# Key and value projections moved into the filter stage of an eight-core backbone layer

## The chip, the cores and the metric

The program runs on 8 cores of one Trainium2 chip, all with the same instructions. Each core owns 256 of the 2048 tokens and works alone: what several cores need, each computes for itself. The metric is the device time of the slowest core in microseconds (us). In this text TensorE is the engine of the matmuls (PE in the profile), VectorE is DVE, ScalarE is ACT, GpSimd is POOL and SyncE is SP.

## The reference, cut to what matters

```python
m = silu(c) @ w_mod + b_mod                      # six modulation vectors; two more for the context
h  = modulate(rmsnorm(x,   norm_mix_pre), sh_mix, sc_mix)
hc = modulate(rmsnorm(ctx, norm_mix_pre), ctx_mod[0], ctx_mod[1])
q, k, v, hy, gl = split_proj(h @ w_in + b_in)    # 512, 512, 512, 3*512 and 2*1024 columns
k_c, v_c = split(hc @ w_in[:, 512:1536] + b_in[512:1536])
y_na = neighbourhood_attention(axial_rope(q), axial_rope(k), v, q, k_c, v_c, na_rpb)
k_circ = hyena_filter(2048, ...)                 # two sine layers, then taps * exp(-t*|decay|), over the sum of |k_circ|
y_hy = x0 * (long_conv(x1 * v_hy, k_circ) + ...) # x0, x1, v_hy: hy through a 3-wide convolution
x = x + g_mix * rmsnorm((sigmoid(gl) gates of y_na @ w_o_na and y_hy @ w_o_hy) @ w_out, ...)
x = x + g_ffn * rmsnorm(conv_ffn(modulate(rmsnorm(x)...)), ...)
```

## The kernel before, in words

The program is a row of phases, each a block of five hand-written instruction streams, one per engine. An engine runs its stream in order; a `wait_ge` on a semaphore is the only link between engines. There is no scheduler. A block ends when all five streams have ended.

`filter_phase` (0 to about 154 us) does four things. Two sine layers: matmuls L323, a chain of seven VectorE operations for each of four quarters, sines on ScalarE. The modulation of the mixing norm: 64 matmuls L312 over eight 1 MB pieces of `w_mod`. The Hyena filter in 32 tiles of 512 channels: a matmul (L336), an exponential on ScalarE (`decays`, L440), their product on VectorE (`kc`, L538), magnitudes on ScalarE (L446) which GpSimd adds up in `ksum` (L301), and a selection on VectorE that goes to DRAM. The norms: squares of all 2048 tokens in eight chunks of 128x2048 (L398, loaded by SP, added by VectorE in L522, the first by GpSimd), and squares of the core's own window (832 tokens) and context (256) in eight chunks (L402), reduced by matmuls L354 and L376, spread by L383. `ksum` is reduced at the end by L387.

`hyena_input_phase` and `hyena_phase` come next. Their code is left as it was, as is that of all phases from the attention on.

`local_phase` (511.8 to 727 us) normalises the window and the context (scale L1300 and L1305, high part L1225 on ScalarE, low part L1317 and L1320), and then runs 46 jobs over 32 weight chunks of 512 KB: 4 key jobs, 18 value jobs, 4 query jobs, 4 `x0` jobs, 16 gate jobs. Each product is three matmuls (`product`: high by high, high by low, low by high; L134 to L136) for each of 8 chunks of the contraction. `Ring` has four weight slots: SP loads (L1015), ScalarE makes the high part (`split_hi`, L1022), GpSimd the low part (`split_lo`, L1027). Beside the jobs runs the second part of the modulation: 64 pieces of `w_mod` of 256 KB, two per job for jobs 1 to 32, their DMAs issued by ScalarE (L1280) behind the evacuation of the job, and weighed on VectorE (L1334, L1337) in four buffers.

## Time and profile before

| | |
|---|---|
| time, median of 3 runs | 1155.64 us (1150.54 to 1156.8) |
| span of the profiled execution (core 3, the slowest) | 1148.6 us |
| spans of the eight cores | 1134.8 to 1148.6 us |
| median less span, the time that lies around it | 7.0 us |
| TensorE busy | 905.2 us (79%) |
| VectorE busy | 770.3 us (67%) |
| GpSimd busy | 495.0 us (43%) |
| ScalarE busy | 420.2 us (37%) |

The span is one execution; the time of a run also holds what lies before its first and after its last instruction. Busy times are sums over the whole program, while each phase has its own limit, so the phases are read one by one. The clock in the rows is the mean clock that TensorE was granted: 1.00 is 2.4 GHz, and half of it is the other level, 1.2 GHz.

### The profile page before, as it was taken

Reading aid. Unit: us, or ns where it says so; the run is one execution under the profiler, and the core shown is the slowest. Engines: PE = TensorE matmul, PEld = TensorE weight load, DVE = VectorE, ACT = ScalarE, POOL = GpSimd, SP = SyncE. Lnnn points to the kernel's source line nnn. Section 1 sums busy time; section 2 is a strip of 40 time slices with the busy share of each in tenths; the row PEclk is TensorE's granted clock in tenths of the full one; section 3 lists DMA queues with packets and bytes.
Section 4 is the critical chain, followed back from the end, with each engine's and each line's share of the span. In section 5 each row is a group of like instructions: output and inputs, shape, how many; then the busy total and the mean of one; then the engine's idle time right before and its main releaser. Section 6 shows DMA issues by size and latency. Waiting matters only on the chain. (4 is left out here: it accounts for less than half of the span.)

```text
span 1148.6 us, 13293 instructions; the slowest of 8 cores (1134.8 to 1148.6 us)
## 1 busy us (share of the span) xinstructions
PE 905.2 (79%) x5170; PEld 725.4 (63%) x5170; DVE 770.3 (67%) x910; ACT 420.2 (37%) x616; POOL 495.0 (43%) x236
## 2 busy tenths in 40 slices
PE   5668469999987765357989979389876769999895
PEld 1123137888863322137989979348765769999895
DVE  5769779895654999948256795647767258888102
ACT  0378543211112211005212344415543447666332
POOL 0136611010000777721311458613254729888583
PEclk9897859999997888667989999769988979999898
DMA  6975633110003100017456885102243416666461
GB/s 177 310 255 157 195 128 110 37 37 19 1 1 128 43 23 0 0 29 237 122 157 209 278 254 160 47 21 73 89 151 92 143 63 178 185 182 185 129 183 54
DMA packets 51367, 139.06 MB, mean 121 GB/s; under 512 B 6173, under 2 KB 10789, under 8 KB 49191
## 3 DMA queue, kind: packets, MB, share of 16 engines
q1 hardware_dynamic: 38375, 113.96, 32.7%
q10 hardware_dynamic: 12930, 24.27, 7.1%
q8 instruction: 41, 0.67, 0.2%
q14 instruction: 21, 0.17, 0.1%
HBM read 129.67 MB, written 5.77 MB: 118 GB/s over the span
## 5 line engine op out<-in xcount | busy, mean ns | idle before, releaser
L1027 POOL TENSOR_TENSOR ring_w_lo<-ring_w_raw,ring_w_hi 128x1024 fp32r<-128x1024 f32 x80 | 194.2, 2436 | 78.0 <-ACT ring_w_hi L1022 77.7
L1027 POOL TENSOR_TENSOR loc_w_lo<-loc_w_raw,loc_w_hi 128x1024 fp32r<-128x1024 f32 x32 | 80.4, 2521 | 129.0 <-ACT loc_w_hi L1022 128.8
L1022 ACT ACTIVATE ring_w_hi<-ring_w_raw 128x1024 fp32r<-128x1024 f32 x80 | 84.4, 1057 | 76.3 <-DMA ring_w_raw<-in_w_down 36.3
L134 PE MATMUL hyin_acc<-hyin_act_hi,hyin_w_hi 128*128 128x512 f32 x256 | 100.8, 394 | 10.3 <-DVE hyin_act_lo L695 10.3
L134 PE MATMUL up_acc<-ffn_hi,ring_w_hi 128*128 128x258 f32 x352 | 100.8, 286 | 7.1 <-DVE ffn_lo L2015 5.6
L135 PE MATMUL hyin_acc<-hyin_act_lo,hyin_w_hi 128*128 128x512 f32 x256 | 100.3, 392 | 0.0
L136 PE MATMUL hyin_acc<-hyin_act_hi,hyin_w_lo 128*128 128x512 f32 x256 | 100.2, 392 | 0.0
L136 PE MATMUL up_acc<-ffn_hi,ring_w_lo 128*128 128x258 f32 x352 | 99.3, 282 | 0.0
L135 PE MATMUL up_acc<-ffn_lo,ring_w_hi 128*128 128x258 f32 x352 | 99.2, 282 | 0.0
L134 PE MATMUL loc_acc<-loc_win_hi,loc_w_hi 128*128 128x260 f32 (+1 forms) x256 | 80.2, 313 | 15.7 <-POOL loc_w_lo L1027 9.8
L1337 DVE SCALAR_TENSOR_TENSOR loc_wm_and_sum<-loc_wm_and_sum,cond 128x512 f32<-128x512 f32 x56 | 62.7, 1119 | 39.5 <-DMA loc_wm_and_sum<-in_w_mod 35.7
L135 PE MATMUL loc_acc<-loc_win_lo,loc_w_hi 128*128 128x260 f32 (+1 forms) x256 | 78.8, 308 | 0.0
L136 PE MATMUL loc_acc<-loc_win_hi,loc_w_lo 128*128 128x260 f32 (+1 forms) x256 | 78.7, 307 | 0.0
L844 PE MATMUL hy_sums<-hy_kc,hy_dft 128*128 128x512 f32 x72 | 49.3, 850 | 30.4 <-DVE hy_spec_d L913 25.2
L134 PEld LDWEIGHTS up_acc<-ffn_hi,ring_w_hi 128*128 128x128 f32 x352 | 67.0, 190 | 8.2 <-issue 6.3
L1027 POOL TENSOR_TENSOR hyin_w_lo<-hyin_w_raw,hyin_w_hi 128x1024 fp32r<-128x1024 f32 x6 | 16.8, 2793 | 123.6 <-ACT hyin_w_hi L1022 123.6
L135 PEld LDWEIGHTS up_acc<-ffn_lo,ring_w_hi 128*128 128x128 f32 x352 | 67.4, 191 | 0.0
L136 PEld LDWEIGHTS up_acc<-ffn_hi,ring_w_lo 128*128 128x128 f32 x352 | 66.9, 190 | 0.0
L1022 ACT ACTIVATE loc_w_hi<-loc_w_raw 128x1024 fp32r<-128x1024 f32 x32 | 33.7, 1058 | 89.4 <-DMA loc_w_raw<-in_w_in 57.8
L301 POOL TENSOR_TENSOR filt_ksum<-filt_ksum,filt_kabs 128x512 f32<-128x512 f32 x32 | 46.5, 1453 | 44.5 <-ACT filt_kabs L446 42.4
L673 ACT ACTIVATE hyin_proj<-hyin_acc,vec 128x512 f32<-128x512 f32 x32 | 21.9, 690 | 118.8 <-PE hyin_acc L136 98.5
L134 PEld LDWEIGHTS hyin_acc<-hyin_act_hi,hyin_w_hi 128*128 128x128 f32 x256 | 48.3, 189 | 22.0 <-issue 9.6
(362 smaller groups left out, 2663.4 us busy)
## 6 DMA issues: line engine op xcount, KB each, us to landing
ring_w_raw<-in_w_up SPq DMA_DIRECT2D x44, 512.0 KB, 3.8
loc_w_raw<-in_w_in SPq DMA_DIRECT2D x32, 512.0 KB, 5.2
loc_wm_and_sum<-in_w_mod ACTq DMA_DIRECT2D x64, 256.0 KB, 4.4
ring_w_raw<-in_w_down SPq DMA_DIRECT2D x22, 512.0 KB, 3.7
filt_wm<-in_w_mod SPq DMA_DIRECT2D x8, 1024.0 KB, 19.5
filt_xs<-in_x SPq DMA_DIRECT2D x8, 1024.0 KB, 14.3
ring_w_raw<-in_w_merge SPq DMA_DIRECT2D x14, 512.0 KB, 3.7
u<-in_x SPq DMA_DIRECT2D x6, 1024.0 KB, 5.3
```

Of the source, the lines that this page charges most:

```text
L134: nc.tensor.matmul(out, w_hi, x_hi, start=first, stop=False)
L135: nc.tensor.matmul(out, w_hi, x_lo, start=False, stop=False)
L136: return nc.tensor.matmul(out, w_lo, x_hi, start=False, stop=last)
L301: nc.gpsimd.tensor_tensor(ksum[:, :], ksum[:, :], kabs[:, n % KABS, :], ALU.add).then_inc(ksum_done, 1)
L673: nc.scalar.activation(proj[:, at], acc[:, c % 2, at], ACT.Identity, bias=vec[:, VEC["b_in"] + U0 + c:VEC["b_in"] + U0 + c + 1]).then_inc( ...
L844: last = nc.tensor.matmul(sums[:, m % PAIRS, part, :], dft[:, r, part, :], src[:, r, :], start=True, stop=True)
L1022: self.nc.scalar.activation(self.hi[:, slot, :, :], self.raw[:, slot, :, :] if there is None else there, ACT.Copy).then_inc(self.hi_done, 1)
L1027: self.nc.gpsimd.tensor_tensor(self.lo[:, slot, :, :], self.raw[:, slot, :, :] if there is None else there, self.hi[:, slot, :, :].bitcast ...
L1337: nc.vector.scalar_tensor_tensor(out, wm[:, n % WM, :], core.cond[:, kk, 0:1], out, ALU.mult, ALU.add).then_inc(mod_step, 1)
```

## The change: what it does

`filter_phase` becomes `front_phase`. It also normalises window and context and projects keys and values, in 30 jobs s = 0 to 29: each of the four key chunks over two window halves and the context, and 2 x 9 value jobs. Jobs 0 to 3 run in step with the normalisation; from job 4 on each step s runs a projection, then filter tile s + 2. ScalarE evacuates a job and makes the decays of tile s + 3; at odd s it makes the magnitudes of both sides of one tile (1024 wide, one buffer: `KABS` is 1, it was 4), at even s a selection that VectorE did before, and in steps 5 to 20 it squares half a chunk of x (128x1024). ScalarE itself issues the load of the next half chunk, into two buffers, where SP issued loads before, into three. All additions of squares and of magnitudes are GpSimd's now. Keys, context keys and values are stored to DRAM by SP. The window's squares come ahead of the second sine layer in TensorE's stream. The phase ends as before, with the sums that the Hyena stages need.

`local_phase` becomes `query_phase`: query, `x0` and gate jobs alone (24 jobs, 24 weight chunks), on the 260 tokens that the core needs. The 64 pieces of `w_mod` go three to a job from job 0 on, issued ahead of the wait for the job. Keys and values are read back at the end.

```diff
-    GROUPS, PER = MOD1 * P // BANK, BANK // P
-    WM, XS, XL, KABS, LAG = 4, 3, 2, 4, 3
...
+        uses = ([("k", n, h) for n in range(2) for h in range(2)] + [("kx", 0, 0), ("kx", 1, 0)] + [("v", 0, t) for t in range(KEY_TILES)]
+                + [(kind, n, h) for n in (2, 3) for kind, h in (("k", 0), ("k", 1), ("kx", 0))] + [("v", 1, t) for t in range(KEY_TILES)])
+        use_of = {use: s for s, use in enumerate(uses)}
+        HEAD = 4
+        SQUARES = {s: s - 5 for s in range(5, 5 + 2 * KD)}
+        MEAN_AT, ROOT_AT, DIAG_AT, SPREAD_AT = 22, 23, 24, 26
...
-            for n in range(2 * N_T):
-                pool.wait_ge(kabs_done, n + 1)
-                pool.wait_ge(ksum_done, n + 1)
-                nc.gpsimd.tensor_tensor(ksum[:, :], ksum[:, :], kabs[:, n % KABS, :], ALU.add).then_inc(ksum_done, 1)
+            def add_squares(i):
+
+                at = ds(XH * (i % 2), XH)
+                pool.wait_ge(x_sq, i + 1)
+                if i >= 2:
+                    pool.wait_ge(x_used, i - 1)
+                    nc.gpsimd.tensor_tensor(xsum[:, at], xsum[:, at], xs[:, i % XS, :], ALU.add).then_inc(x_used, 1)
+                else:
+                    nc.gpsimd.tensor_copy(xsum[:, at], xs[:, i % XS, :]).then_inc(x_used, 1)
+
+            def add_magnitudes(t):
+
+                pool.wait_ge(kabs_done, t + 1)
+                pool.wait_ge(ksum_done, t + 1)
+                nc.gpsimd.tensor_tensor(ksum[:, :, :], ksum[:, :, :], kabs[:, t % KABS, :, :], ALU.add).then_inc(ksum_done, 1)
+            for s in range(len(uses)):
+                if s >= HEAD and s % 2 == 0:
+                    add_magnitudes(s // 2)
+                if s in (7, 8):
+                    ring.split_lo(pool, s - 3)
+                if s in (16, 17):
+                    ring.split_lo(pool, s - 10)
+                if s in SQUARES:
+                    add_squares(SQUARES[s])
+            add_magnitudes(N_T - 1)
...
-                if n >= 4:
-                    pe.wait_ge(kc_done, n - 3)
-                nc.tensor.matmul(ps_h[:, ds(BANK * (n % 4), BANK)], sines[:, s, ds(P * t, P)], w3[:, ds(D_HYENA * s, D_HYENA)],
+                if n >= TP:
+                    pe.wait_ge(kc_done, n - TP + 1)
+                nc.tensor.matmul(ps_s[:, n % TP, :], sines[:, s, ds(P * t, P)], w3[:, ds(D_HYENA * s, D_HYENA)],
...
                 modulation(c)
+                for k in range(2 * c, 2 * c + 2):
+                    local_squares(k)
-            for n in range(2 * N_T):
-                tile(n)
+            pe.wait_ge(ctx_copied, 1)
+            for kk in range(KD):
+                pe.wait_ge(act_lo_done, kk + 1)
+                for s in range(HEAD):
+                    if kk == 0 and s % 2 == 0:
+                        pe.wait_ge(ring.ready, s // 2 + 1)
+                    last = window_keys(s, kk)
+                    if kk == KD - 1:
+                        last.then_inc(mm_done, 1)
+            for s in range(HEAD, len(uses)):
+                kind, n, _h = uses[s]
+                if kind == "kx" and n == 0:
+                    pe.wait_ge(act_lo_done, 2 * KD)
+                if kind == "v":
+                    pe.wait_ge(ring.ready, chunk_of_v[n] + 2)
+                else:
+                    pe.wait_ge(ring.ready, chunk_of_k[n] + 1)
+                pe.wait_ge(evac, s - 3)
+                for kk in range(KD):
+                    last = values(s, kk) if kind == "v" else window_keys(s, kk) if kind == "k" else context_keys(s, kk)
+                last.then_inc(mm_done, 1)
+                tile(s + 2)
+                if s == MEAN_AT:
+
+                    pe.wait_ge(x_used, 2 * KD)
+                    pe.wait_ge(scaled, 2 * KD)
+                if s >= SPREAD_AT:
+                    g = s - SPREAD_AT
+                    pe.wait_ge(diag_done, PER * (g + 1))
+                    if g:
+                        pe.wait_ge(rs_copied, g)
+                    nc.tensor.matmul(ps_n[:, :], all_ones[:, :], diag[:, ds(BANK * g, BANK)], start=True, stop=True).then_inc(spread, 1)
...
+            def magnitudes(t):
+
+                act.wait_ge(kc_done, 2 * t + 2)
+                if t >= KABS:
+                    act.wait_ge(ksum_done, t - KABS + 2)
+                nc.scalar.activation(kabs[:, t % KABS, :, :], kc[:, t % 2, :, :], ACT.Abs).then_inc(kabs_done, 1)
...
+            def load_tokens(i):
+
+                if i >= XS:
+                    act.wait_ge(x_used, i - XS + 1)
+                act.dma_start(xs[:, i % XS, :], d["x"][i // 2][:, ds(XH * (i % 2), XH)]).then_inc(x_in[i % XS], 16)
+
+            def square(i):
+                act.wait_ge(x_in[i % XS], 16 * (i // XS) + 16)
+                nc.scalar.activation(xs[:, i % XS, :], xs[:, i % XS, :], ACT.Square).then_inc(x_sq, 1)
+
...
-            for n in range(2 * N_T + LAG):
-                if n < 2 * N_T:
-                    decays(n)
-                if n >= LAG:
-                    magnitudes(n - LAG)
...
+            for s in range(len(uses)):
+                if s >= HEAD and s + 3 < 2 * N_T:
+                    decays(s + 3)
+                evacuate(s)
+                if s in (3, 5):
+                    partners(s // 2 - 1)
+                if s in (7, 8):
+                    ring.split_hi(act, s - 3)
+                if s in (16, 17):
+                    ring.split_hi(act, s - 10)
...
+                if s >= HEAD and s % 2 == 0:
+                    select(s // 2)
+                if s >= HEAD + 1 and s % 2 == 1:
+                    magnitudes((s - 1) // 2)
+                if s >= HEAD + 2 and s % 2 == 0:
+                    store(s // 2 - 1)
+                if s in SQUARES:
+                    i = SQUARES[s]
+                    if i + 1 < 2 * KD:
+                        load_tokens(i + 1)
+                    square(i)
...
+def query_phase(nc, core):
+        jobs = [("q", Q0 + n) for n in range(KH)] + [("x0", X00 + n) for n in range(KH)] + [("gate", GATE0 + n) for n in range(2 * KD)]
-        pieces = {j: range(2 * j - 2, min(2 * j, PIECES)) for j in range(1, PIECES // 2 + 1)}
+        pieces = {j: range(PIECES_OF_JOB * j, min(PIECES_OF_JOB * (j + 1), PIECES)) for j in range(len(jobs))}
+                    sp.dma_start(k, d["k"].rearrange("c p t -> p c t")).then_inc(keys_in, 16)
+                    sp.dma_start(core.raw["kx"][:, :, :], d["kx"].rearrange("c p t -> p c t")).then_inc(keys_in, 16)
+            sp.dma_start(v[:, 0:KEY_TILES - 1, :], d["v"][0:KEY_TILES - 1].rearrange("t p c -> p t c")).then_inc(keys_in, 16)
+            sp.dma_start(v[0:GRID_W, KEY_TILES - 1, :], d["v"][KEY_TILES - 1, 0:GRID_W, :]).then_inc(keys_in, 16)
+            sp.wait_ge(keys_in, 64)
...
-                for n in pieces.get(j, ()):
+            for j, (kind, c) in enumerate(jobs):
+                for n in pieces[j]:
                     g, kk = divmod(n, KD)
                     if n >= WM:
                         act.wait_ge(mod_step, n - WM + 1)
                     act.dma_start(wm[:, n % WM, :], d["w_mod"][:, kk // (KD // 2), kk % (KD // 2), ds(P * MOD1 + BANK * g, BANK)]
                                   ).then_inc(wm_in[n % WM], 16)
+                act.wait_ge(mm_done, j + 1)
+                src = acc[:, j % BANKS, :]
...
+                if j + ring.slots < len(jobs):
+                    ring.split_hi(act, j + ring.slots)
```

The orders below show two places. First GpSimd's stream where the magnitudes are added up (`ksum`, `kabs`), before:

```order
L289 MEMSET filt_all_ones 128x128
L290 MEMSET rs 128x512
L291 MEMSET filt_ksum 128x512
L296 ISA
L296 TENSOR_TENSOR filt_xsum<-filt_xsum,filt_xs 128x2048 [waits filt_x_used,filt_x_sq]
L301 TENSOR_TENSOR filt_ksum<-filt_ksum,filt_kabs 128x512 [waits filt_ksum_done,filt_kabs_done] x32
```

And in the changed kernel, from step 8 on (`u` is the sum of squares, `front_stat` holds the squares, `front_w_lo` is a weight chunk's low part):

```order
L390 TENSOR_TENSOR front_ksum<-front_ksum,front_kabs 128x1024 [waits front_ksum_done,front_kabs_done]
L1348 TENSOR_TENSOR front_w_lo<-front_w_raw,front_w_hi 128x1024 [waits front_w_hi_done]
L382 TENSOR_TENSOR u<-u,front_stat 128x1024 [waits front_x_used,front_x_sq] x2
L390 TENSOR_TENSOR front_ksum<-front_ksum,front_kabs 128x1024 [waits front_ksum_done,front_kabs_done]
L382 TENSOR_TENSOR u<-u,front_stat 128x1024 [waits front_x_used,front_x_sq] x2
L390 TENSOR_TENSOR front_ksum<-front_ksum,front_kabs 128x1024 [waits front_ksum_done,front_kabs_done]
L382 TENSOR_TENSOR u<-u,front_stat 128x1024 [waits front_x_used,front_x_sq] x2
```

One addition of 2048 and then 32 of 512 in a row have become additions of 1024 of two kinds that take turns: each pair of steps has one of magnitudes and two of squares, the magnitudes first.

ScalarE's stream in the filter stage, before (`filt_dec` is a decay, `filt_kabs` a magnitude, `filt_xs` a square):

```order
L446 ACTIVATE filt_kabs<-filt_kc 128x512 [waits filt_ksum_done,filt_kc_done]
L440 ACTIVATE filt_dec<-filt_decay,filt_drop,filt_neg_t 128x512 [waits filt_kc_done]
L446 ACTIVATE filt_kabs<-filt_kc 128x512 [waits filt_ksum_done,filt_kc_done]
L398 ACTIVATE filt_xs<-filt_xs 128x2048 [waits filt_x_in0]
L440 ACTIVATE filt_dec<-filt_decay,filt_drop,filt_neg_t 128x512 [waits filt_kc_done]
L456 DMA scratch_kc<-filt_ksel 128x512 [waits filt_sel_done]
```

And in the changed kernel, from the magnitudes of step 9 to those of step 11 (`front_v_buf` is a job's evacuation, `front_ksel` the selection):

```order
L601 ACTIVATE front_kabs<-front_kc 128x1024 [waits front_ksum_done,front_kc_done]
L622 DMA front_stat<-in_x 128x1024 [waits front_x_used]
L626 ACTIVATE front_stat<-front_stat 128x1024 [waits front_x_in0]
L582 ACTIVATE front_dec<-front_decay,front_drop,front_neg_t 128x512 [waits front_kc_done]
L656 ACTIVATE front_v_buf<-front_ps_h 128x256 [waits front_v_stored1,front_w_used]
L594 ACTIVATE front_ksel<-front_kc,corec 128x512 [waits front_kc_stored1,front_kc_done]
L606 DMA scratch_kc<-front_ksel 128x512 [waits front_sel_done]
L622 DMA front_stat<-in_x 128x1024 [waits front_x_used]
L626 ACTIVATE front_stat<-front_stat 128x1024 [waits front_x_in1]
L582 ACTIVATE front_dec<-front_decay,front_drop,front_neg_t 128x512 [waits front_kc_done]
```

The load of x stands ahead of each square now and waits until GpSimd has used the buffer; the evacuation of the next job stands behind it.

ScalarE's stream at the `x0` jobs, before (the DMA rows of `in_w_mod` are the pieces, `loc_w_hi` is a weight split, the rows with `loc_acc` are evacuations):

```order
L1022 ACTIVATE loc_w_hi<-loc_w_raw 128x1024 [waits loc_w_in1]
L1259 ACTIVATE q<-loc_acc,loc_q_bias 128x260 [waits loc_w_used]
L1280 DMA loc_wm_and_sum<-in_w_mod 128x512 [waits loc_mod_step] x2
L1022 ACTIVATE loc_w_hi<-loc_w_raw 128x1024 [waits loc_w_in2]
L1263 ACTIVATE loc_x_proj<-loc_acc,vec 128x260 [waits loc_w_used]
L1242 DMA loc_temp<-q 32x1040 [waits loc_rotated,loc_evac]
```

And in the changed kernel:

```order
L1343 ACTIVATE query_w_hi<-query_w_raw 128x1024 [waits query_w_in0]
L1488 DMA query_wm<-in_w_mod 128x512 [waits query_mod_step] x3
L1499 ACTIVATE query_x_proj<-query_acc,vec 128x260 [waits query_w_used]
L1343 ACTIVATE query_w_hi<-query_w_raw 128x1024 [waits query_w_in1]
L1488 DMA query_wm<-in_w_mod 128x512 [waits query_mod_step] x3
L1499 ACTIVATE query_x_proj<-query_acc,vec 128x260 [waits front_x_sq,query_w_used]
```

The pieces are three to a job instead of two, and the weight split of the next chunk stands behind the evacuation instead of behind the pieces.

## Rows read from the trace of the kernel before

**Rows 1.** Windows by stage: length, busy us of five engines, TensorE clock, DMA share, GB/s.

```profile
0.00:154.00 154.00, 98.91 (x256) 31.21 (x256) 109.65 (x120) 79.56 (x101) 53.06 (x43) 0.84 0.68 204
...
346.00:511.80 165.80, 99.92 (x244) 48.56 (x244) 137.27 (x90) 26.68 (x34) 92.62 (x32) 0.77 0.10 34
511.80:727.00 215.20, 190.32 (x1366) 185.88 (x1366) 128.23 (x140) 69.45 (x100) 80.48 (x33) 0.93 0.64 193
```

**Rows 2.** Window of the projection jobs in the local stage, same columns.

```profile
640.00:688.00 48.00, 38.05 (x291) 36.83 (x290) 40.72 (x41) 19.47 (x26) 27.62 (x12) 0.96 0.88 274
```

**Rows 3.** Timeline of TensorE, filter stage: start, duration, instruction, idle before it.

```profile
49.94 9.04 PE L312 MATMUL filt_ps_s<-filt_wm,cond 128*2 128x512 f32 x16 [10.18 <-DMA filt_wm<-in_w_mod]
...
66.62 0.67 PE L336 MATMUL filt_ps_h<-filt_w,filt_sines 128*128 128x512 f32 x1 [0.30 <-PE filt_ps_s L312]
```

**Rows 4.** Costliest groups, filter stage: instruction, count; busy us, mean ns; idle before.

```profile
L336 PE MATMUL filt_ps_h<-filt_w,filt_sines 128*128 128x512 f32 x64 | 36.4, 684 | 13.6 <-DVE filt_kc L538 13.3 <-PE filt_ps_s L312 0.3
...
L440 ACT ACTIVATE filt_dec<-filt_decay,filt_drop,filt_neg_t 128x512 f32<-128x512 f32 x32 | 25.6, 799 | 0.0
...
L402 ACT ACTIVATE filt_xl<-filt_xl 128x1088 f32<-128x1088 f32 x8 | 8.8, 1098 | 1.8 <-DMA filt_xl<-in_ctx 1.8
L354 PE MATMUL filt_ps_n<-filt_xl,mean 128*32 128x416 f32 x32 | 7.8, 572 | 3.0 <-ACT filt_xl L402 3.0
L383 PE MATMUL filt_ps_s<-filt_xs,filt_all_ones 128*128 128x512 f32 x8 | 7.5, 1096 | 14.3 <-DVE filt_xs L554 13.6 <-ACT u L481 0.7
...
L354 PE MATMUL filt_ps_n<-filt_xl,mean 128*32 128x256 f32 x16 | 5.4, 422 | 0.0
...
L376 PE MATMUL filt_ps_m<-mean,filt_xsum 128*128 128x1 f32 x32 | 4.4, 242 | 0.0
```

**Rows 5.** The same view of VectorE's reciprocal, Hyena input stage.

```profile
L713 DVE RECIPROCAL rs<-rs 128x512 f32<-128x512 f32 x1 | 3.3, 3344 | 0.0
```

**Rows 6.** The same view of GpSimd's additions of 128x1024, Hyena stage.

```profile
L987 POOL TENSOR_TENSOR hy_total<-hy_total,hy_prod 128x1024 f32<-128x1024 f32 x6 | 20.2, 3366 | 0.0
...
L982 POOL TENSOR_TENSOR hy_total<-hy_total,hy_prod 128x1024 f32<-128x1024 f32 x7 | 17.4, 2491 | 23.1 <-DVE hy_prod L935 20.8 <-issue 2.3
```

**Rows 7.** The same view of the local stage.

```profile
L1027 POOL TENSOR_TENSOR loc_w_lo<-loc_w_raw,loc_w_hi 128x1024 fp32r<-128x1024 f32 x32 | 80.4, 2521 | 129.0 <-ACT loc_w_hi L1022 128.8
L1337 DVE SCALAR_TENSOR_TENSOR loc_wm_and_sum<-loc_wm_and_sum,cond 128x512 f32<-128x512 f32 x56 | 62.7, 1119 | 39.5 <-DMA loc_wm_and_sum<-in_w_mod 35.7
...
L1022 ACT ACTIVATE loc_w_hi<-loc_w_raw 128x1024 fp32r<-128x1024 f32 x32 | 33.7, 1058 | 89.4 <-DMA loc_w_raw<-in_w_in 57.8 <-DVE loc_wm_and_sum L1337 15.7 <-issue 12.3
...
L1317 DVE SCALAR_TENSOR_TENSOR loc_win_lo<-kv,loc_col,loc_win_hi 128x832 fp32r<-128x832 f32 x8 | 9.8, 1225 | 0.0
...
L1300 DVE SCALAR_TENSOR_TENSOR kv<-kv,loc_col,loc_ms 128x832 f32<-128x832 f32 x8 | 8.6, 1072 | 8.6 <-PE loc_ms L1142 6.5 <-DMA kv<-in_xw 2.1
...
L1320 DVE SCALAR_TENSOR_TENSOR loc_ctx_lo<-gates,loc_col,loc_ctx_hi 128x256 fp32r<-128x256 f32 x8 | 3.8, 480 | 0.2 <-ACT loc_ctx_hi L1225 0.2
```

**Rows 8.** Timeline of ScalarE, local stage: two value jobs, then a projection and a gate.

```profile
603.44 0.39 ACT L1257 ACTIVATE kv<-loc_acc 128x256 f32<-128x256 f32 x1 [2.49 <-PE loc_acc L136]
...
606.32 0.38 ACT L1257 ACTIVATE kv<-loc_acc 128x256 f32<-128x256 f32 x1 [2.49 <-PE loc_acc L136]
...
640.38 0.48 ACT L1259 ACTIVATE q<-loc_acc,loc_q_bias 128x260 f32<-128x260 f32 x1 [2.56 <-PE loc_acc L136]
...
643.74 0.33 ACTq L1280 DMA_DIRECT2D loc_wm_and_sum<-in_w_mod  x1
...
685.41 0.46 ACT L1265 ACTIVATE gates<-loc_acc,vec 128x258 f32<-128x258 f32 x1
```

**Rows 9.** DMA issues, local stage: count, KB each, median us to landing.

```profile
loc_w_raw<-in_w_in SPq DMA_DIRECT2D x32, 512.0 KB, 5.2
loc_wm_and_sum<-in_w_mod ACTq DMA_DIRECT2D x64, 256.0 KB, 4.4
```

890 lines of the change are left out of this document (493 added, 397 removed).

## The prediction

> **What bounds the kernel now.** I read the windows by stage first. The two stages that the change touches last 154.0 and 215.2 us, and TensorE is busy for 98.9 and 190.3 us of them [rows 1]: in the local stage it is the bound, in the filter stage it is free for a third of the time. GpSimd is busy for only 53.1 of the 154 us. Whoever puts projections into the filter stage can therefore hope to fill TensorE's 55 free us. The timeline shows that this room isn't spread evenly: the first filter tile starts at 66.6 us, and 10.2 us ahead of it TensorE waited for a piece of `w_mod` [rows 3]. The groups then give the price of one instruction of each kind [rows 4, 6, 7], and ScalarE's timeline the pace of the jobs: value jobs follow each other in 2.88 us, but from 640.4 to 685.4 us ten jobs with two pieces of `w_mod` each take 4.5 us apiece [rows 8]. There the DMA is the limit or near it: 0.88 busy, 274 GB/s [rows 2].
>
> **The front, its start.** Window squares now stand between the modulation and the second sine layer. The squares cost ScalarE 8.8 us and TensorE 13.2 (7.8 + 5.4) [rows 4], and with two buffers the engines take turns, so I count 22 us, less the 10 us that TensorE waited there before [rows 3]: the last reduction ends near 66.6 + 12 = 79. Behind it come the root, the reciprocal of 3.3 us [rows 5], and the spread by matmuls (each spread of 512 columns costs 7.5 / 4 = 1.9 us [rows 4]; three of about that size), in all some 11 us: the first scaling at 90. Bounds: 77 if all squares hide, 97 if the wait for `w_mod` stays too. The window then costs VectorE per chunk a scaling of 1.07 us, now cut in two halves, a low part of 1.22 [rows 7], and every second time a tap, 2.8 us by my count; TensorE needs 12 matmuls of 416 columns, which by the value job's 24 matmuls of 256 in 2.88 us [rows 8] are 2.3 us, so it waits. Eight chunks: 22 us, to 112. The context: 16 operations of 0.48 us [rows 7], 8 us, to 120. Job 4 is evacuated at about 124.
>
> **The front, its steps.** TensorE needs 2.9 us for a job [rows 8] and at most 36.4 / 32 = 1.1 us for a tile [rows 4], 3.9 us a step. But steps 7 to 21 hang on a chain between ScalarE and GpSimd. `magnitudes` has one buffer, so each needs the addition of the one before. `load_tokens(i + 1)` waits on ScalarE until GpSimd has added square i - 1. And GpSimd's order puts the magnitudes' addition of an even step ahead of that step's square, though those magnitudes are made by ScalarE only in the odd step behind it. Followed from one `magnitudes` to the next, over two steps: addition of magnitudes 2.49, addition of a square 2.49 [rows 6], DMA issue 0.33 [rows 8], square 1.06 (by the split of the same shape [rows 7]), addition of that square 2.49, issue 0.33, square 1.06, a decay 0.80 [rows 4], evacuation 0.39 [rows 8], magnitudes 1.06: 12.5 us. The second square also waits for its x: the load was issued some 3.9 us earlier (square, addition, issue), and loads of 512 KB took 5.2 us to land [rows 9], so up to 1.3 us more; I take 13.4 us for the round, 6.7 us a step, against 3.9 that TensorE needs. What is queued behind ScalarE's wait is the evacuation of the next jobs, and TensorE may run only four jobs ahead of it; so TensorE waits.
>
> From job 4 to the magnitudes of step 7 I count four steps of 4 us, to 140. Seven rounds to those of step 21: 94 us. Four weight splits of 2.52 us [rows 7] stand in GpSimd's stream in between; I count 8 of their 10 us. That is 242. Then two additions (5), the means 4.4 [rows 4]: 251. Jobs 23 to 29 at TensorE's pace, 7 x 3.9 = 27, with four spreads of 1.9: 286. Behind the last one a copy, magnitudes, an addition of 2.5, the reduction and a reciprocal, about 8: the front ends near **294 instead of 154, +140 us**. Bounds: without any chain, 124 + 26 x 3.9 + 20 = 245, +91. With additions at the 3.37 us that the slower group shows [rows 6], 21 of them add 0.9 each, and the start at 97 adds 7: 320, +166. I take the 2.49 us, since VectorE has little to do in these steps.
>
> **The local stage.** Gone are the window of 832 tokens, the context, 4 key and 18 value jobs, 8 weight chunks. What stays is a start of some 22 us: a first load of 5.2 us, the spread, 8 chunks of about 1 us, a first pair of jobs at 260 columns. Then 22 jobs. Twenty of them carry three pieces: 0.51 + 3 x 0.256 = 1.3 MB, which at the 274 GB/s of [rows 2] is 4.7 us. Four buffers and 4.4 us to landing [rows 9] plus 1.1 to weigh a piece [rows 7] give one piece in 1.4 us, 4.2 for three; with ScalarE's own work between them I take **5.0 us a job**. Bounds: 2.9, TensorE alone; and 6.7, if a piece goes on costing half of the 4.5 us. So 22 + 100 + 7 for the last two jobs; the keys and values (4.5 MB) come behind the last weights and cost about 5 at the end: 134 to 138, take 136, **-79 us** (bounds -124 and -47).
>
> The rest of the program isn't touched. The selection that moved from VectorE to ScalarE, the stores and the rotations are hidden in the steps, where both engines wait; if the steps ran at TensorE's pace, ScalarE's 3.5 us a step would still fit.
>
> **The sum.** +140 - 79 = +61 against the profiled span of 1148.6: 1209.6, and with the 7.0 us around it that the median of the runs shows, **1217 us**. Its own range, with one end each at half its bounds: 1195 to 1250.
>
> **Rivals.**
> *TensorE paces the front, slower all the same (0.12).* If the handover between ScalarE and GpSimd hides, because additions are quicker than the rows say, the front costs +91 and the local stage gives back 79: +12, 1168. For it: GpSimd was idle for 100 of 154 us [rows 1]. Against it: a chain doesn't ask for busy engines, only for turns.
> *TensorE's pace in both stages, not slower (0.08).* Pieces issued ahead of the wait for a job no longer hold up ScalarE's evacuation, so the query jobs run at 2.9 us, 91 us in all, -124; with a front of +91 this is -33, 1123. It decides where a query job takes less than about 4.4 us, and only if the front has no chain. Against it: 0.88 of the DMA was busy with two pieces a job [rows 2].
> *The clock (0.10).* TensorE had 0.93 of its clock where it was busy for 190 of 215 us, and 0.77 where it was busy for 100 of 166 [rows 1]. In the front it would be busy for 3.9 of 6.7 us. If the lower level then holds throughout, a step costs 7.8 us, more than the chain: 25 steps of 7.8 behind 124, and 20, are 339, +185; query jobs of 5.8 us give 155, -60: +125, 1281. At 0.77 on the mean a step is 5.1 us, below the chain, and only jobs 23 to 29 lose, 8 us. The Trainium skill, "TensorE: Matmul & The Clock Gate", section "Why this matters for your kernels", asks for no long idle gaps between bursts of matmuls, or the clock drops; by that rule this rival is what an interleaved stream brings. The trace of the Hyena stage agrees as far as its 0.77 goes, which is a mean over both levels and not the lower one throughout.
> *Pieces no cheaper (0.12).* Query jobs at 6.7 us: -47 instead of -79, 1249.
>
> A second rule speaks against the change. The Trainium skill, "SBUF — State Buffer", section "Who interferes with whom", says that VectorE and GpSimd lock each other out of a shared port while one reads two operands there. The two groups of additions of one shape, 3.37 and 2.49 us [rows 6], agree with some such wait. By it each round may gain one held addition, 0.9 us, 6 in all.
>
> **How the numbers follow.** The forecast holds 0.58, the rivals 0.12, 0.08, 0.10 and 0.12. About 0.5% (6 us) is what a measurement tells from no change. Faster than that comes only from the second rival, 0.08; within it, 0.03, from between the first two; slower holds 0.89. The range from 1165 to 1262 takes in the first and the last rival and the bounds of the forecast; it leaves out the second and most of the clock's.
>
> **What would show it.** In the profile of the changed kernel, between about 130 and 245 us: a round of about 13.4 us in which GpSimd has three additions and ScalarE's waits before the load of x end with GpSimd's `u`; TensorE busy for little over half; the means near 250 and the end of the front near 294. In the query stage, jobs about 5 us apart until the pieces end, and a stage of 136 us. I am wrong if the steps are 4 us apart, if the rounds are released by DMA or by TensorE, or if the query stage saves over 100 us.

## The result, and the profile after

The changed kernel takes **1294.05 us** (1292.03 to 1328.39), the kernel before beside it 1156.22: a ratio of 1.1206, with a 95% interval of 1.116 to 1.1252. The forecast was slower, 1217 us. The 1328.39 is one of the slower executions that any kernel on these cores shows now and then; ratios and intervals leave them out. The direction came out; the loss is 138 us where 61 were forecast, and the time lies above the range's end of 1262.

The windows of the changed kernel by stage: front, query, the rest; the two Hyena stages lie between the first two. Columns as in [rows 1]: start and end, length, busy us of TensorE, its weight loads, VectorE, ScalarE and GpSimd, granted clock, DMA share, GB/s.

```profile
0.00:320.50 320.50, 218.68 (x990) 151.27 (x990) 129.92 (x160) 122.79 (x172) 94.65 (x49) 0.85 0.46 134
...
675.80:870.00 194.20, 103.99 (x644) 101.40 (x644) 84.93 (x109) 41.21 (x57) 57.94 (x25) 0.71 0.61 185
870.00:1292.40 422.40, 342.56 (x2536) 318.28 (x2536) 243.41 (x376) 197.32 (x327) 248.20 (x120) 0.89 0.40 121
```

The front takes 320.5 us where the filter stage took 154.0 [rows 1], +166.5. The query stage takes 194.2 where the local stage took 215.2, -21.0. The two Hyena stages are 2.5 shorter (355.3 against 357.8), the rest 0.8 longer (422.4 against 421.6). The sum is +143.8, and 1292.4 - 1148.6 is 143.8. So the whole loss lies in the two stages that the change touches. TensorE was busy for 98.9 + 190.3 = 289 of their 369 us [rows 1] and idle for 80; it is now busy for 323 of 515 us and idle for 192. The change did not fill idle time, it made more. The busy time grew too, by 34 us, for nearly the same matmuls (1622 before, 1634 now).

The front cut where the prediction had cut it: to the first scaling, to the end of job 4, to the magnitudes of step 7, to those of step 21, to the end.

```profile
0.00:94.70 94.70, 57.88 (x153) 14.63 (x154) 40.09 (x43) 26.61 (x36) 5.84 (x11) 0.90 0.67 193
94.70:151.70 57.00, 34.26 (x131) 29.56 (x131) 29.34 (x46) 22.14 (x31) 9.71 (x5) 0.78 0.11 36
151.70:168.10 16.40, 16.40 (x113) 14.00 (x113) 11.87 (x12) 8.74 (x13) 4.47 (x2) 1.00 0.71 186
168.10:261.60 93.50, 67.09 (x359) 56.73 (x357) 21.22 (x24) 43.48 (x60) 57.37 (x25) 0.84 0.51 141
261.60:320.50 58.90, 43.05 (x238) 36.33 (x238) 27.39 (x35) 21.83 (x34) 17.27 (x7) 0.79 0.33 109
```

The forecast lengths were 90, 34, 16, 94 + 8 (the 8 for weight splits) and 52. Only the second piece is far off: 57.0 us. The rounds are 8.5 us shorter than forecast and the end is 6.9 us longer, which nearly cancels.

Two of TensorE's waits in this front that the forecast did not have at this length:

```profile
PE front_ps_m L536 <- POOL u L382: 14.2, 1, 14.2
...
PE front_ps_h L134 <- ACT u L647: 11.3, 1, 11.3
```

The first lies in the end: the means wait for GpSimd's last squares. The second lies ahead of job 4: its first product waits for the evacuation of a key job, which stands in ScalarE's stream behind the high parts of the context.

**Inside the second piece.** VectorE's timeline, from the first scaling (L829) on: start, duration, instruction, idle time before it and its releaser.

```profile
94.74 0.65 DVE L829 SCALAR_TENSOR_TENSOR front_x_win<-front_x_win,front_col,front_ps_n 128x416 f32<-128x416 f32 x1 [1.51 <-issue]
...
105.46 0.69 DVE L770 TENSOR_TENSOR front_kc<-front_ps_s,front_dec 128x512 f32<-128x512 f32 x1 [5.20 <-PE front_ps_s L449]
...
115.56 0.69 DVE L770 TENSOR_TENSOR front_kc<-front_ps_s,front_dec 128x512 f32<-128x512 f32 x1 [5.19 <-PE front_ps_s L449]
```

TensorE in the same stretch: a pair of filter tiles, then the first product behind it.

```profile
104.40 1.02 PE L449 MATMUL front_ps_s<-front_w,front_sines 128*128 128x512 f32 x2
108.31 0.46 PE L134 MATMUL front_ps_h<-front_win_hi,front_w_hi 128*128 128x416 f32 x1 [2.89 <-DVE front_win_lo L847]
...
118.41 0.46 PE L134 MATMUL front_ps_h<-front_win_hi,front_w_hi 128*128 128x416 f32 x1 [2.89 <-DVE front_win_lo L847]
```

Both engines wait in turn. In VectorE's order the tap (L770, decay times filter tile) stands behind the low part of an odd chunk; the tile that it needs stands in TensorE's order behind the products of that same chunk. So VectorE stands for 5.2 us until TensorE has multiplied, then makes the next chunks, and TensorE stands for 2.89 us until the first is there. A pair of chunks takes 118.41 - 108.31 = 10.1 us; the prediction had 22 us for eight chunks, 5.5 a pair.

**The rounds.** ScalarE from step 11 on: the magnitudes (L601) and the squares (L626); below it GpSimd's additions of magnitudes (L390) and squares (L382).

```profile
194.90 1.05 ACT L601 ACTIVATE front_kabs<-front_kc 128x1024 f32<-128x1024 f32 x1
201.17 1.06 ACT L626 ACTIVATE front_stat<-front_stat 128x1024 f32<-128x1024 f32 x1 [5.22 <-POOL u L382]
205.28 1.06 ACT L626 ACTIVATE front_stat<-front_stat 128x1024 f32<-128x1024 f32 x1 [1.46 <-DMA front_stat<-in_x]
207.21 1.05 ACT L601 ACTIVATE front_kabs<-front_kc 128x1024 f32<-128x1024 f32 x1
...
219.74 1.04 ACT L601 ACTIVATE front_kabs<-front_kc 128x1024 f32<-128x1024 f32 x1
```

```profile
196.03 2.37 POOL L390 TENSOR_TENSOR front_ksum<-front_ksum,front_kabs 128x1024 f32<-128x1024 f32 x1 [4.32 <-ACT front_kabs L601]
198.35 2.41 POOL L382 TENSOR_TENSOR u<-u,front_stat 128x1024 f32<-128x1024 f32 x1
202.31 2.36 POOL L382 TENSOR_TENSOR u<-u,front_stat 128x1024 f32<-128x1024 f32 x1 [1.55 <-ACT front_stat L626]
```

From 194.90 to 207.21 is a round of 12.31 us, and the next takes 12.53. The chain is the one that the prediction followed: magnitudes, their addition, the addition of a square, the load, the square, its addition, the load, the square, the magnitudes. ScalarE's long wait, 5.22 us, ends with GpSimd's `u`; the second square waits 1.46 us for its x. The seven rounds take 11.6, 15.2, 12.3, 12.5, 13.5, 15.3 and 13.1 us; the first two and the sixth have weight splits in them.

**The query stage.** Its waits: engine, instruction and what it waited for, us in total, times, longest. (ScalarE's longest, 47.8 us, is the wait for the first weights and lies almost wholly ahead of the stage.)

```profile
ACT query_w_hi L1343 <- DMA query_w_raw<-in_w_in: 85.4, 16, 47.8
DVE query_mod_sum L1545 <- DMA query_wm<-in_w_mod: 83.0, 24, 14.3
...
PE query_ms L1441 <- DVE query_mod_sum L1545: 77.4, 8, 13.9
```

TensorE waits for 77.4 us in eight waits, one at each sum `modulation(g)` (L1441), until VectorE has weighed eight pieces. In the local stage the same sum cost one wait:

```profile
PE loc_ms L1167 <- DVE loc_wm_and_sum L1337: 4.0, 1, 4.0
```

One such wait on TensorE's timeline: the last product ahead of the sum, the sum, one of the products behind it.

```profile
723.94 0.28 PE L136 MATMUL query_acc<-query_own_hi,query_w_lo 128*128 128x260 f32 x1
738.10 1.87 PE L1441 MATMUL query_ms<-query_ones,query_mod_sum 128*128 128x1 f32 x8 [13.88 <-DVE query_mod_sum L1545]
...
740.19 0.42 PE L135 MATMUL query_acc<-query_own_lo,query_w_hi 128*128 128x260 f32 x1
```

And what ScalarE did ahead of it: an evacuation (L1494), a weight split (L1343), the issues of three pieces (L1488).

```profile
708.18 4.28 ACTq L1488 DMA_DIRECT2D query_wm<-in_w_mod  x3
718.51 0.48 ACT L1494 ACTIVATE q<-query_acc,query_q_bias 128x260 f32<-128x260 f32 x1 [9.38 <-PE query_acc L136]
722.86 1.06 ACT L1343 ACTIVATE query_w_hi<-query_w_raw 128x1024 fp32r<-128x1024 f32 x1 [3.86 <-DMA query_w_raw<-in_w_in]
722.86 1.30 ACTq L1488 DMA_DIRECT2D query_wm<-in_w_mod  x3
```

ScalarE issued no piece from 712.5 (708.18 + 4.28) to 722.9 us: it waited for TensorE's job (9.38 us of idle time) and then 3.86 us for the load of the next weights. Meanwhile VectorE had no piece to weigh, and so TensorE's sum came late. Each of the three waits for another. From the first evacuation (696.4 us) to the last (868.4) 23 jobs take 172 us, 7.5 a job, where the prediction had 5.0; the start of the stage up to there, 20.6 us, is as forecast (22 us with the second job). The transfers themselves are not slower: the issues, with their count, KB each and median us to landing, stand at 4.2 and 4.9 us against 4.4 and 5.2 [rows 9].

```profile
query_wm<-in_w_mod ACTq DMA_DIRECT2D x64, 256.0 KB, 4.2
query_w_raw<-in_w_in SPq DMA_DIRECT2D x24, 512.0 KB, 4.9
```

### The profile page after: what moved, and what is told of

Same layout as the page of the kernel before. It is cut to its first block and busy times, and to the rows that moved or that the text cites. A ratio compares the mean times of both kernels' runs of the same rounds, so it can differ in the third digit from the quotient of the medians.

```text
span 1292.4 us, 13428 instructions; the slowest of 8 cores (1275.3 to 1292.4 us)
## 1 busy us (share of the span) xinstructions
PE 939.6 (73%) x5182; PEld 764.2 (59%) x5182; DVE 738.7 (57%) x918; ACT 435.6 (34%) x644; POOL 515.3 (40%) x234
## 5 line engine op out<-in xcount | busy, mean ns | idle before, releaser
L1343 ACT ACTIVATE ring_w_hi<-ring_w_raw 128x1024 fp32r<-128x1024 f32 x80 | 84.5, 1059 | 77.1 <-DMA ring_w_raw<-in_w_down 36.9
L1545 DVE SCALAR_TENSOR_TENSOR query_mod_sum<-query_wm,cond,query_mod_sum 128x512 f32<-128x512 f32 x56 | 58.6, 1047 | 86.1 <-DMA query_wm<-in_w_mod 83.0
L1348 POOL TENSOR_TENSOR query_w_lo<-query_w_raw,query_w_hi 128x1024 fp32r<-128x1024 f32 x24 | 57.8, 2415 | 117.3 <-ACT query_w_hi L1343 117.3
L770 DVE TENSOR_TENSOR front_kc<-front_ps_s,front_dec 128x512 f32<-128x512 f32 x32 | 22.0, 691 | 118.7 <-PE front_ps_s L449 54.0
L390 POOL TENSOR_TENSOR front_ksum<-front_ksum,front_kabs 128x1024 f32<-128x1024 f32 x16 | 38.5, 2403 | 109.5 <-ACT front_kabs L601 109.5
L1441 PE MATMUL query_ms<-query_ones,query_mod_sum 128*128 128x1 f32 x64 | 14.9, 355 | 77.4 <-DVE query_mod_sum L1545 77.4
L134 PE MATMUL query_acc<-query_own_hi,query_w_hi 128*128 128x260 f32 x192 | 63.8, 332 | 8.6 <-DVE query_own_lo L1531 5.3
L135 PE MATMUL query_acc<-query_own_lo,query_w_hi 128*128 128x260 f32 x192 | 62.0, 323 | 0.0
L136 PE MATMUL query_acc<-query_own_hi,query_w_lo 128*128 128x260 f32 x192 | 61.6, 321 | 0.0
```

Of the source, the lines that this page charges most:

```text
L134: nc.tensor.matmul(out, w_hi, x_hi, start=first, stop=False)
L135: nc.tensor.matmul(out, w_hi, x_lo, start=False, stop=False)
L136: return nc.tensor.matmul(out, w_lo, x_hi, start=False, stop=last)
L390: nc.gpsimd.tensor_tensor(ksum[:, :, :], ksum[:, :, :], kabs[:, t % KABS, :, :], ALU.add).then_inc(ksum_done, 1)
L770: nc.vector.tensor_tensor(kc[:, b, s, :], ps_s[:, n % TP, :], dec[:, n % DEC, :], ALU.mult).then_inc(kc_done, 1)
L1343: self.nc.scalar.activation(self.hi[:, slot, :, :], self.raw[:, slot, :, :] if there is None else there, ACT.Copy).then_inc(self.hi_done, 1)
```

## The experiments

All are edits of the changed kernel. The theory: most of the surplus over the forecast is two waits between streams, the sum that stands too near its pieces and the taps that stand too near their tile. The main rivals: bytes, the clock, and ScalarE's other wait for its weights. Times are medians; "earlier" is against 1294.05 us.

**The sum two jobs later.** One line in `query_phase`:

```diff
         sums_at = {min(j for j in pieces if ...): g for g in range(GROUPS)}
+        sums_at = {j + 2: g for j, g in sums_at.items()}
```

> Query stage only: each sum over eight pieces of w_mod (L1441) stands two jobs later in TensorE's stream. Theory LINE (TensorE stands in its stream at each sum until the pieces issued in the same job have landed and been weighed, 77 us in eight waits): the waits fall below 15 us, the query stage goes from 188 to about 140 us, the time from 1294 to 1240 to 1255 us. Rival SPLIT (ScalarE, which waits for a weight load ahead of the next pieces, sets the pace and the sums only show it): the wait moves from the sums to the weights, the stage stays within 10 us of 188, the time 1284 to 1296. Rival BYTES (1.3 MB a job cannot come faster): as SPLIT, with the DMA over 0.85 busy.

Measured: 1246.87 us, ratio 1.082 (1.0783 to 1.0857), 47 earlier. The query stage shrinks from 194.2 to 152.3 us, the rows of the same two waits to these:

```profile
PE query_ms L1442 <- DVE query_mod_sum L1546: 41.4, 5, 9.9
DVE query_mod_sum L1546 <- DMA query_wm<-in_w_mod: 40.8, 23, 6.9
```

The time is in the range expected of theory LINE, though the sum's wait only fell by half, not below 15 us. The place of the sum gives back 42 of the 58 us by which this stage is longer than forecast. What is left of the wait says that two jobs are not enough, or that the pieces now come at a pace of their own.

**The weight split a job later.** The wait of 3.86 us above is for a load into the slot that the job just evacuated had used. Here ScalarE makes that split one job later, so that the next pieces don't stand behind it.

```diff
-                if j + ring.slots < len(jobs):
-                    ring.split_hi(act, j + ring.slots)
+                if j >= 1 and j + ring.slots - 1 < len(jobs):
+                    ring.split_hi(act, j + ring.slots - 1)
```

> Query stage only: ScalarE splits the weights of job j + 3 behind job j, not those of job j + 4, so that the load it waits for was issued one job earlier. LINE: the pieces of a job leave up to 4 us earlier, but TensorE still stands at eight sums for pieces of the same job: 8 to 25 us less, 1269 to 1286. SPLIT: the pace of ScalarE goes from 7.6 us a job to about 5, 40 us or more less, 1254 or lower. BYTES: no change, 1288 to 1298.

Measured: 1272.06 us, ratio 1.1034 (1.1003 to 1.1065), 22 earlier. The stage takes 179.2 us. The time is in the range that LINE gave: the split's wait costs something by itself, with the sum where it was.

**Both of them.**

> Query stage only: the sums two jobs later and the weight split one job later. If the two waits are separate, 47 + 22 us less: 1225. If they are two ends of one chain (ScalarE late with the pieces, TensorE waiting for them), the sum is less: 1232 to 1245, and what is left is the wait of ScalarE for a free piece buffer (four buffers, 4.2 us to landing).

Measured: 1249.46 us, ratio 1.0852 (1.0816 to 1.0888): no gain in time over the later sum alone, and above both ranges of the expectation. (The stage takes 145.0 us against 152.3, so a few us of it may be real.) So the two are not separate prices of 47 and 22 us; they are two places of one loop (pieces, weighing, sum, job, evacuation, pieces), and opening it at the sum is enough.

**Eight buffers for the pieces, beside both.** `WM = 8` instead of 4.

> As the run with the sums two jobs later and the split one job later, and eight piece buffers instead of four. Theory BUFFERS (ScalarE's stream stands at the piece whose buffer isn't weighed yet, and evacuations and splits behind it): 8 to 20 us less than with four buffers. Rival BYTES (28.7 MB of weights and pieces at some 270 GB/s, 105 us of the stage, are what is left): less than 5 us, with the DMA over 0.85 busy through the jobs.

Measured: 1247.35 us, ratio 1.0831 (1.0778 to 1.0883), no gain. That the pieces still lacked buffers, with the sums and splits moved, is refuted; in the changed kernel as it was it was not tried. Windows of this kernel's query stage:

```profile
710.00:730.00 20.00, 16.39 (x111) 16.17 (x110) 16.80 (x23) 5.17 (x7) 9.18 (x5) 0.81 0.94 285
730.00:750.00 20.00, 11.45 (x76) 10.82 (x75) 19.28 (x21) 5.56 (x7) 8.27 (x4) 0.79 0.72 246
...
790.00:810.00 20.00, 9.62 (x56) 9.32 (x55) 6.52 (x8) 3.91 (x5) 7.01 (x3) 0.66 1.02 343
```

What bounds it changes along the way: at 710 and 790 the DMA is full (0.94 and 1.02), at 730 VectorE is (19.28 of 20 us).

**Fewer bytes, beside the eight buffers.** Each piece brings 64 of its 512 columns. The rest is left out: VectorE sets the eight buffers to zero at the start of the stage (3.5 us; its wait for the first tokens behind that is 1.4 us instead of 5.4), and that line is not shown.

```diff
-                    act.dma_start(wm[:, n % WM, :], d["w_mod"][:, ..., ds(P * MOD1 + BANK * g, BANK)]
+                    act.dma_start(wm[:, n % WM, 0:64], d["w_mod"][:, ..., ds(P * MOD1 + BANK * g, 64)]
```

> As the run with sums and split later and eight buffers (1247), but each piece of w_mod brings 64 of its 512 columns, the rest stays zero: 14.7 MB of the 37 MB of the query stage are left out, the instructions stay. BYTES (what is left of the stage, 146 us, is set by 1.3 MB a job): the jobs come at TensorE's pace, 3 to 4 us, and the stage takes 105 to 118 us: 1208 to 1222. Rival STREAMS (order of the engines' streams, whatever the bytes): within 8 us of 1247.

Measured: 1230.48 us, ratio 1.0667 (1.0635 to 1.0698), 17 earlier than with all bytes, between what the two theories gave. The stage takes 134.9 us (673.0 to 807.9) instead of 144.4 (676.5 to 820.9), 9.5 less; the rest of the gain lies in stages with the same code. With the bytes gone the DMA share falls and VectorE stays full:

```profile
730.00:770.00 40.00, 26.66 (x177) 26.24 (x178) 37.87 (x38) 10.06 (x15) 18.48 (x7) 0.79 0.32 92
```

So once the sums are moved, the bytes hold about 10 us of the stage, and behind them VectorE is next. The last section tells what it is full with.

**Squares ahead of magnitudes in GpSimd's order.** At an even step, the addition of the square stands first:

```diff
-                if s >= HEAD and s % 2 == 0:
-                    add_magnitudes(s // 2)
...
                 if s in SQUARES:
                     add_squares(SQUARES[s])
+                if s >= HEAD and s % 2 == 0:
+                    add_magnitudes(s // 2)
```

> Front stage only: in GpSimd's stream the addition of an even step's square stands ahead of the addition of the magnitudes, which ScalarE makes a step later. Theory ORDER (the order makes a chain of 12.4 us for two steps): the round of two steps goes from 12.4 to about 8.6 us, seven rounds, 24 to 30 us less: 1264 to 1270. Rival PACE (TensorE at its lower clock, 7.7 us and more for a step, sets the round): within 6 us of 1294.

Measured: 1262.87 us, ratio 1.0945 (1.0904 to 1.0987), 31 earlier. The magnitudes on ScalarE's timeline, and the window of the same seven rounds:

```profile
177.01 1.05 ACT L601 ACTIVATE front_kabs<-front_kc 128x1024 f32<-128x1024 f32 x1
186.42 1.05 ACT L601 ACTIVATE front_kabs<-front_kc 128x1024 f32<-128x1024 f32 x1
195.04 1.05 ACT L601 ACTIVATE front_kabs<-front_kc 128x1024 f32<-128x1024 f32 x1
```

```profile
165.25:235.50 70.25, 62.25 (x366) 54.13 (x364) 31.78 (x26) 43.34 (x61) 60.42 (x26) 0.94 0.60 186
```

An undisturbed round falls from 12.3 to between 8.6 and 9.4 us, the seven of them (8.6 to 11.8 us each) from 93.5 to 70.25. TensorE does the same work in them and is busy for 62 of 70 us instead of 67 of 93.5; GpSimd, with 60.42 of 70.25, is now near its own limit. The other 5.5 us that the front loses lie in its end, where the wait for the last squares falls from 14.2 to 5.2 us. The length of the rounds, then, came from the order of two additions, as the prediction read it from the streams.

**The taps where their tile is already there.** VectorE makes a tap one pair of chunks later.

```diff
-                if n < KD and n % 2:
-                    taps(2 + n // 2)
+                if n in (3, 5, 7):
+                    taps(n // 2 + 1)
+                if n == KD + 1:
+                    taps(5)
```

> Front stage only: while the window is normalised, VectorE takes the taps of a filter tile two chunks later than that tile stands in TensorE's stream. Theory TURNS (VectorE waits for the tile behind two chunks of products, 5.2 us four times, then TensorE waits for the next low part, 2.9 us; a pair of chunks takes 10.1 us): a pair takes 6 to 7 us, and the context is normalised beside the last products: job 4 is evacuated 15 to 22 us earlier, 1272 to 1280. Rival CLOCK (TensorE is at the lower level in this loop and 24 matmuls of 416 columns need 8.3 us by themselves): 4 us less at most, 1290 or more.

Measured: 1275.37 us, ratio 1.104 (1.0989 to 1.109), 19 earlier. The first two taps of the loop, where 5.20 and 5.19 us of waiting stood:

```profile
106.62 0.69 DVE L770 TENSOR_TENSOR front_kc<-front_ps_s,front_dec 128x512 f32<-128x512 f32 x1
...
112.01 0.69 DVE L770 TENSOR_TENSOR front_kc<-front_ps_s,front_dec 128x512 f32<-128x512 f32 x1 [0.48 <-PE front_ps_s L449]
```

The pair takes 5.4 us (106.62 to 112.01), what the prediction had forecast for it. About 1.2 of the 4.7 us saved are TensorE's own: the 24 products of a pair, which took 6.2 us between the waits (108.31 to 114.50, some of them 0.55 us long, the others 0.35), take 4.9 (106.02 to 110.96, all 0.35 behind the first). Job 4 is evacuated at 137.83 us instead of 151.73, 13.9 earlier where 15 to 22 were expected.

**The second sine layer ahead of the squares.** TensorE does `modulation(0)`, both halves of the layer, and only then the window's squares and the other sums.

```diff
+            modulation(0)
             for c in range(2):
-                modulation(c)
-                for k in range(2 * c, 2 * c + 2):
-                    local_squares(k)
                 pe.wait_ge(layer, c + 1)
                 filter_layer(1, c)
-            for g in range(2, GROUPS):
+            for g in range(1, GROUPS):
                 modulation(g)
-                for k in range(2 * g, 2 * g + 2):
+                for k in range(2 * g - 2, 2 * g):
                     local_squares(k)
+            for k in range(2 * GROUPS - 2, 2 * GROUPS):
+                local_squares(k)
```

> Front stage only: TensorE's stream has both halves of the second sine layer right behind the first modulation, and the window's squares two modulations later. Theory ORDER (squares that wait for ScalarE stand ahead of the layer and of the next modulation, 10.2 us idle in one place, and VectorE's chains start 14 us late): the first scaling comes 14 to 20 us earlier than 94.7 us, 1274 to 1281. Rival DATA (the pieces of w_mod and the window's tokens come no faster): TensorE waits for DMA instead, 6 us less at most, 1288 or more.

Measured: 1281.9 us, ratio 1.1144 (1.1102 to 1.1186), 12 earlier. VectorE's first chain of the second layer, its first work on the modulation's result, and the first scaling:

```profile
32.42 1.34 DVE L796 TENSOR_SCALAR u<-front_ps_h,front_hid 128x1024 f32<-128x1024 f32 x1 [1.46 <-PE front_ps_h L429]
...
78.26 0.19 DVE L805 TENSOR_TENSOR mod<-front_ps_m,vec 128x32 f32<-128x32 f32 x1 [31.18 <-PE front_ps_m L490]
...
87.46 0.65 DVE L829 SCALAR_TENSOR_TENSOR front_x_win<-front_x_win,front_col,front_ps_n 128x416 f32<-128x416 f32 x1 [2.01 <-issue]
```

The layer starts at 32.42 us instead of 45.86, 13.4 us earlier, and the scaling at 87.46 instead of 94.74, 7.3 earlier. That is half of the 14 us expected at least: VectorE is done with the layer early and then stands for 31.18 us until TensorE has the modulation (L490), so the sums of the modulation and the squares set this time, with the layer or without it. TensorE's waits for the squares fall from 18.5 to 0.9 us, and those for pieces of `w_mod` rise from 0.9 to 13.0, as the rival about the data had said for a part.

**All edits together** (the later taps, both orders, the later sums and splits, eight buffers).

> All edits together: order of GpSimd's additions, taps later, sine layer ahead of the squares, sums later, split later, eight piece buffers. If the waits are separate their gains add: 31 + 19 + 17 in the front, 55 to 65 in the query stage, 1294 less 122 to 132: 1162 to 1172, slower than before by 1 to 2%. If TensorE's own pace takes over in the front (3.9 us a step at full clock) part of the 67 is lost: 1175 to 1190.

Measured: 1193.22 us, ratio 1.0368 (1.0324 to 1.0411), 101 earlier. That misses the expectation: by 21 us the range for gains that add, and by 3 us the range for TensorE's own pace. The single gains (31, 19, 12, 47) add up to 109, which gives 1185. The windows of its front and query stage:

```profile
0.00:267.80 267.80, 207.03 (x990) 145.34 (x990) 139.46 (x160) 122.79 (x173) 97.45 (x49) 0.90 0.54 160
...
623.30:770.10 146.80, 95.49 (x644) 92.42 (x644) 99.32 (x109) 40.67 (x57) 58.91 (x25) 0.78 0.78 245
```

With these waits mended, the front costs +113.8 and the later stage gives back 68.4. TensorE tells why. In the front it is busy for 108.1 us more than before and idle for 60.8 us where it was idle for 55.1: the work that moved there has lengthened the stage by its own time, and the room that it should have filled is still idle. In the query stage TensorE is busy for 94.8 us less and idle for 51.3 us where it was idle for 24.9. Its longest waits among those that the change brought, two in the front and one in the query stage:

```profile
PE front_ps_h L134 <- ACT u L647: 9.4, 1, 9.4
...
PE front_ps_m L536 <- POOL u L382: 6.5, 1, 6.5
```

```profile
PE query_ms L1444 <- DVE query_mod_sum L1548: 29.3, 7, 9.6
```

**The same, with keys read back behind the last weights.** SP's loads of `k` and `kx` stand behind all weight loads, not ahead of the last three.

```diff
-                if c == len(jobs) - 4:
-                    sp.dma_start(k, ...).then_inc(keys_in, 16)
-                    sp.dma_start(core.raw["kx"][:, :, :], ...).then_inc(keys_in, 16)
+            sp.dma_start(k, ...).then_inc(keys_in, 16)
+            sp.dma_start(core.raw["kx"][:, :, :], ...).then_inc(keys_in, 16)
```

> As the run with all edits (1193), and the keys are read back behind the last weight chunk instead of ahead of the last three. If the 13 to 16 us for which ScalarE waits for a weight chunk behind the 2.2 MB of keys are on the path: 5 to 10 us less, 1183 to 1188. If the stage is set by its bytes, the same bytes come in another order: within 3 us of 1193.

Measured: 1192.06 us, ratio 1.0319 (1.0289 to 1.035): 1 us less, which these runs can't tell from none; the 5 to 10 us did not come. No version that was run beats the kernel before.

## Why the prediction was right or wrong, point by point

**The first scaling** at 90 us (77 to 97): 94.74, within its bounds. The last reduction ends at 84.8 where 79 was forecast, and the chain behind it takes 9.9 us where 11 were; the run with the other order brings the scaling 7 us forward.

**The window and context, "Job 4 is evacuated at about 124": failed.** It is 151.73. Of the surplus of 28 us, 5 are the later start. The step that failed is "TensorE needs 12 matmuls ..., so it waits", with 15 of the other 23: the prediction summed VectorE's work and let TensorE wait, but did not ask for what VectorE's tap waits. The run with later taps shows it: the pair falls from 10.1 to 5.4 us, the piece from 57.0 to 41.9, and the kernel by 19 us. The 8 us that remain above the forecast were not taken apart; the first product starts 3.5 us behind the first scaling, and job 4 still waits (9.5 us instead of 11.3) for an evacuation that ScalarE makes only behind the context's high parts.

**Seven rounds, 94 us**, and 8 for splits: the mechanism held, 93.5 with the splits in, 8.5 below the 102. The chain and its releasers came out; undisturbed rounds take 12.3 to 12.5 us, where the value taken was 13.4. That this is the sum of 12.5 is partly luck: the wait of 1.46 us for x is in it, additions took 2.4 and not 2.49 us, and ScalarE's instructions overlap a little. The run with the exchanged additions shows the cause by taking it away. The **end of the front** took 58.9 us, forecast 52: the last squares, for which the sum had 5 us, kept TensorE waiting for 14.2. In the run with shorter rounds that wait is 5.2 us and the end 53.4.

**The local stage, "5.0 us a job" and -79: failed**, and by the most: -21, outside the bound of -47. The price was built from transfers (4.7 us by the rate, 4.2 by the buffers), as if the pieces came in a stream of their own. The step that was not asked: where the sum stands. Before, the last piece of sum g was issued in job 4g + 4 and the sum stood behind job 4g + 8, four jobs later; three pieces a job put both into the same job for six of the eight sums (one job apart for the other two), and ScalarE issues the next pieces only behind the evacuation. The description of the change named what moved, the split behind the evacuation with it, and the prediction gave it no price. Of the surplus of 58 us the run with the sum two jobs later takes 42 off the stage (and 47 off the time); the run with the split alone gives 22, and both together 45, so they are one loop. The stages of these runs, 145 to 152 us, come within 16 us of the forecast's 136. One reading of the kernel was wrong as well: only the values come behind the last weights; the keys are read back ahead of the last three. The run that moved them shows that this matters little.

**The rivals.** TensorE's pace in either stage: refuted by the rounds and by jobs of 7.5 us. "Pieces no cheaper" (-47) has the sign of what happened, but not the mechanism: landing times did not rise. The clock: TensorE had 0.84 in the rounds and 0.71 in the query stage, so neither of the two levels held throughout. Ahead of the wait of 13.88 us a product of 260 columns took 0.28 us and behind it 0.42, so a long wait costs a little more than itself. In the run with the exchanged additions TensorE was busy for 62 of 70 us at 0.94, in the changed kernel for 67 of 93.5 at 0.84: there the clock was lower where the waits were longer. The Trainium skill, "TensorE: Matmul & The Clock Gate", section "Why this matters for your kernels", asks for no long idle gaps between bursts; the trace agrees, with those two numbers. Its price was not isolated by any run. A bound is the growth of TensorE's busy time in the two stages, 34 us for nearly the same matmuls, where the prediction had 8; how much of that lay on the path is not shown. "VectorE and GpSimd lock each other out", priced at 6 us: the additions on GpSimd took 2.33 to 2.41 us in the rounds, below the 2.49 of [rows 6], so nothing of it shows there. What VectorE shows of it elsewhere stands in the last section.

**The sum.** 61 forecast, and 26.5 more in the front, 58 more in the query stage, 1.7 less in the rest: 143.8. The two waits that the prediction did not list gave back 19 and 47 us in their single runs, 66 of these 84.5.

**What stays open.** Why the mended kernel is still some 40 us behind is known only as far as its windows tell: in the two stages TensorE is busy for 13 us more than before and idle for 32 us more, 26 of these in the query stage, where the sums still make it wait for 29.3 us. No run moved the sums further, none took away TensorE's waits for the key job's evacuation or for the last squares by themselves, and none held the clock.

## What to carry to other kernels

Before moving work between streams that run in order, list each wait at its new place and count how many steps lie between it and the instruction that feeds it: a sum put into the job that issues its last load stood in a stage 58 us longer than forecast, and two jobs of distance took 42 of them off. Idle time of an engine is no room by itself; it is room only if the moved work arrives without waiting for the engines that caused the idle time. In the version with all edits TensorE's idle time in the front was as long as before, 61 us against 55, with 108 us of work added. A price made from a transfer rate alone holds only if nothing in the issuing engine's order stands ahead of the transfer.

## What the runs showed of the hardware

A small VectorE operation became ten times as long beside GpSimd. In the kernel with eight buffers, of two operations of one shape (128x2), one took 0.21 us and the next 2.37:

```profile
735.85 0.21 DVE L1553 TENSOR_SCALAR query_x_proj<-query_x_proj,corec 128x2 f32<-128x2 f32 x1
735.98 2.37 DVE L1554 TENSOR_SCALAR query_x_proj<-query_x_proj,corec 128x2 f32<-128x2 f32 x1
```

GpSimd's subtraction of that moment:

```profile
735.90 2.42 POOL L1348 TENSOR_TENSOR query_w_lo<-query_w_raw,query_w_hi 128x1024 fp32r<-128x1024 f32 x1 [0.52 <-ACT query_w_hi L1343]
```

It starts at 735.90 and ends at 738.32; the long operation ends at 738.35. The Trainium skill, "SBUF — State Buffer", section "Who interferes with whom", tells of a port that VectorE and GpSimd lock for each other. The two ends, 0.03 us apart, agree with that; no run took GpSimd's work away to prove it. It is no single case. In the query stage of that kernel 17 of VectorE's 109 instructions took over 0.5 us longer than the shortest of the same line and shape, and each of the 17 overlaps one of GpSimd's subtractions; together they are 30 us longer, of 94.6 us that VectorE is busy. In the run with fewer bytes it is 22 instructions and 42 of 110 us, in the changed kernel 13 and 21 of 85, in the local stage before 17 and 30 of 128. So where VectorE is full in these runs it is busy partly with waiting, if the overlap is the cause. The change did not bring this: the local stage before had more of it.
